# Splitting the transfers of 76-row tiles, and a product behind the sum of squares, in a decoder step on eight cores

## What was changed

Loads of the 76-row tiles `gpf`, `gpm` and `x_own` become two each, one of rows 0 to 63 and one of the other 12. Each store of a block of y becomes two, of the core's own 64 rows and of the sample's 8 rows; the 4 rows of zeros and halo are no longer stored. The counts that are waited for follow. `wo_rows` and `dn_rows` of the last block now stand in `h_rows` and `y_rows`, behind the sum of the squares and ahead of the wait for the root.

```diff
+    ROWS = ((0, OWN), (OWN, M - OWN))
...
             if u == U_UP + 4 * PER_D:
                 sp.wait_ge(wo_evac, 4)
-                sy.dma_start(gpf[:], gpf_d.to_broadcast([M, D])).then_inc(gpf_landed, 16)
+                for a, n in ROWS:
+                    sy.dma_start(gpf[a:a + n, :], gpf_d.to_broadcast([n, D])).then_inc(gpf_landed, 16)
...
         for j in range(NBLK_D):
             sp.wait_ge(y_done, j + 1)
-            sy.dma_start(y_out[:, BLK * j:BLK * (j + 1)], y_sb[:, BLK * j:BLK * (j + 1)]).then_inc(y_stored, 16)
+            for a, b in ((Q0 + HALO, M), (S0, Q0)):
+                sy.dma_start(y_out[a:b, BLK * j:BLK * (j + 1)], y_sb[a:b, BLK * j:BLK * (j + 1)]).then_inc(y_stored, 16)
         for i in range(2):
             sp.wait_ge(hist_stored[i], 32 * (N_UP // 2))
-        sp.wait_ge(y_stored, 16 * NBLK_D)
+        sp.wait_ge(y_stored, 2 * 16 * NBLK_D)
...
         pool.wait_ge(o_ready, 2)
-        pl.dma_start(gpm[:], gpm_d.to_broadcast([M, D])).then_inc(gpm_landed, 16)
-        pl.dma_start(x_own[:], xown).then_inc(res_landed, 16)
+        for a, n in ROWS:
+            pl.dma_start(gpm[a:a + n, :], gpm_d.to_broadcast([n, D])).then_inc(gpm_landed, 16)
+        for a, n in ROWS:
+            pl.dma_start(x_own[a:a + n, :], xown[a:a + n, :]).then_inc(res_landed, 16)
...
         def h_rows():
             dve.wait_ge(wo_sq, 4)
             v.tensor_reduce(st1[:, 0:1], ssq[:], AX.X, ALU.add).then_inc(wo_sum, 1)
+            wo_rows(NBLK_D - 1)
             dve.wait_ge(wo_root, 1)
...
         def y_rows():
             dve.wait_ge(dn_sq, 4)
             v.tensor_reduce(st1[:, 2:3], ssy[:], AX.X, ALU.add).then_inc(dn_sum, 1)
+            dn_rows(NBLK_D - 1)
             dve.wait_ge(dn_root, 1)
...
-        for j in range(NBLK_D):
-            at(last_of(U_WO, j) + HI - j // 3, wo_rows, j)
+        for j in range(NBLK_D - 1):
+            at(last_of(U_WO, j) + HI, wo_rows, j)
         at(HTAIL, h_rows)
...
-        dn_rows(NBLK_D - 1)
         y_rows()
```

More of the change, by code:

```diff
@@ L1032, in wo_rows @@
             dve.wait_ge(wo_sq, j + 1)
-            dve.wait_ge(gpm_landed, 16)
+            dve.wait_ge(gpm_landed, 32)
             c = slice(BLK * j, BLK * (j + 1))
@@ L1042, in h_rows @@
             dve.wait_ge(wo_evac, 4)
-            dve.wait_ge(res_landed, 16)
+            dve.wait_ge(res_landed, 32)
             dve.wait_ge(va_stored, 16)
@@ L1114, in dn_rows @@
             dve.wait_ge(dn_sq, j + 1)
-            dve.wait_ge(gpf_landed, 16)
+            dve.wait_ge(gpf_landed, 32)
             c = slice(BLK * j, BLK * (j + 1))
```

## What the kernel has to compute

```python
def rmsnorm(x, g):
    xf = x.astype(jnp.float32)
    y = xf * lax.rsqrt(jnp.mean(xf * xf, axis=-1, keepdims=True) + EPS)
    return (y * g.astype(jnp.float32)).astype(x.dtype)

def layer(x, conv_hist, attend, lp, lam, lam_init):
    ...
    mix = jnp.concatenate([a_out, b_out.astype(a_out.dtype)], axis=-1) @ lp['w_out']
    h = x + rmsnorm(mix, lp['g_post_mix'])
    up = rmsnorm(h, lp['g_pre_ffn']) @ lp['w_up']
    c, new_hist = causal_dwconv(conv_hist, up, lp['w_conv'], lp['b_conv'])
    gate, val = jnp.split(c, 2, axis=-1)
    y = (jax.nn.gelu(gate) * val) @ lp['w_down']
    return h + rmsnorm(y, lp['g_post_ffn']), k, vb, new_hist, va
```

## Baseline

| | |
|---|---|
| median of 3 runs | 876.87 us (842.23 to 889.21) |
| the profiled execution | 840.37 us |
| its span, slowest core (core 2) | 838.2 us |
| spans of the cores | 826.1 to 838.2 us |
| mean granted clock, core 2 | 0.987 |
| TensorE busy | 778.5 us (93%) |
| VectorE busy | 609.2 us (73%) |
| ScalarE busy | 495.4 us (59%) |
| moved by DMA | 224.07 MB, mean 267 GB/s |
| the chain that ended last | TensorE 49%, DMA 28%, VectorE 14% |

### Profiler output for the unedited kernel

One profiled execution on the slowest core, in us unless ns is written; L12 is line 12 of the kernel. 1 busy time (PEld: TensorE's weight loads), 2 busy tenths in 40 slices (PEclk: granted clock), 3 DMA queues, 4 the chain that ended last, 5 costly groups with the idle time before them and its releaser, 6 DMA issues.

```text
span 838.2 us, 11971 instructions; the slowest of 8 cores (826.1 to 838.2 us)
## 1 busy us (share of the span) xinstructions
PE 778.5 (93%) x4630; PEld 547.4 (65%) x4630; DVE 609.2 (73%) x834; ACT 495.4 (59%) x656; POOL 50.4 (6%) x64
## 2 busy tenths in 40 slices
PE   5999999999999998999899998999999999999994
PEld 5977776899899875766555554655555555665452
DVE  4875454434554445299999998999989999978784
ACT  5944463324232245368587777768677768867672
POOL 0133012200112000010000000000000000000000
PEclk9999999999999999999899999999999999999997
DMA  8848678824655287499999999999999999999981
GB/s 248 263 150 258 222 276 285 293 79 103 162 174 195 86 272 244 157 274 346 341 323 309 331 338 317 341 319 342 324 327 331 329 327 328 331 329 334 326 323 36
DMA packets 64197, 224.07 MB, mean 267 GB/s; under 512 B 8909, under 2 KB 9369, under 8 KB 63913
## 3 DMA queue, kind: packets, MB, share of 16 engines
q1 hardware_dynamic: 59197, 204.97, 74.9%
q0 software_dynamic: 4944, 18.35, 6.8%
HBM read 221.86 MB, written 1.43 MB: 266 GB/s over the span
## 4 chain that ended last, share of the span: by engine, by line
PE 49%; DMA 28%; DVE 14%; ACT 3%; SPq 3%; issue 2%; DVEq 0%; ACTq 0%
DMA out_hist<-up_sb 17%; DMA wraw<-in_wstream 10%; PE pb L1315 8%; PE pb L1317 8%; DVE wl L895 8%; PE pb L1316 8%; PE pb L1206 7%; PE pb L1208 7%; PE pb L1207 7%; DMA xr<-in_xall 1%; ACT wh L613 1%; DVE cvg L1093 1%; PE pb L1401 1%; DVE up_sb L1082 1%; PE pb L1341 1%
## 5 line engine op out<-in xcount | busy, mean ns | idle before, releaser
L895 DVE TENSOR_TENSOR wl<-wraw,wh 128x1024 fp32r<-128x1024 f32 x374 | 444.4, 1221 | 109.4 <-ACT wh L613 107.8
L613 ACT ACTIVATE wh<-wraw 128x1024 fp32r<-128x1024 f32 x374 | 377.8, 1052 | 120.0 <-DMA wraw<-in_wstream 52.5
L1206 PE MATMUL pb<-xh,wh 128*128 128x260 f32 x512 | 149.3, 292 | 12.4 <-DVE xl L880 9.8
L1315 PE MATMUL pb<-wh,hh 128*76 128x512 f32 x352 | 143.3, 407 | 6.0 <-DVE wl L895 4.5
L1207 PE MATMUL pb<-xl,wh 128*128 128x260 f32 x512 | 146.6, 286 | 0.0
L1208 PE MATMUL pb<-xh,wl 128*128 128x260 f32 x512 | 146.4, 286 | 0.0
L1316 PE MATMUL pb<-wh,hl 128*76 128x512 f32 x352 | 139.7, 397 | 0.0
L1317 PE MATMUL pb<-wl,hh 128*76 128x512 f32 x352 | 139.5, 396 | 0.0
L1206 PEld LDWEIGHTS pb<-xh,wh 128*128 128x128 f32 x512 | 98.0, 191 | 18.9 <-issue 13.6
L1207 PEld LDWEIGHTS pb<-xl,wh 128*128 128x128 f32 x512 | 98.4, 192 | 0.0
L1208 PEld LDWEIGHTS pb<-xh,wl 128*128 128x128 f32 x512 | 98.3, 192 | 0.0
(11 more groups left out here) (183 smaller groups left out, 694.6 us busy)
## 6 DMA issues: line engine op xcount, KB each, us to landing
wraw<-in_wstream SPq DMA_DIRECT2D x374, 512.0 KB, 16.5
xr<-in_xall SPq DMA_DIRECT2D x7, 524.0 KB, 14.4
wraw<-in_wstream SPq DMA_DIRECT2D x4, 256.0 KB, 5.8
out_hist<-up_sb SPq DMA_DIRECT2D x44, 4.0 KB
gpm<-in_gpm POOLq DMA_DIRECT2D x1, 608.0 KB, 12.1
x_own<-in_xown POOLq DMA_DIRECT2D x1, 608.0 KB, 15.1
gpf<-in_gpf SPq DMA_DIRECT2D x1, 608.0 KB
out_y<-y_sb SPq DMA_DIRECT2D x4, 152.0 KB
```

What stands on the lines that cost most here:

```text
L613: sc.activation(wh[hi_of[u]][:], wraw[slot_of[u]][:], ACT.Copy).then_inc(w_hi, 1)
L895: v.tensor_tensor(wl[slot_of[u]][:], wraw[slot_of[u]][:], wh[hi_of[u]][:].bitcast(F32), ALU.subtract).then_inc(w_lo, 1)
L1206: mm(out, whi, xhi, start=first, stop=False)
L1315: mm(out, xhi, whi, start=first, stop=False)
```

## On the chip

New time over old: 0.994, so faster.

| | before | after |
|---|---|---|
| median | 842.44 us (6 runs) | 837.04 us (6 runs) |
| ratio, 95% interval | | 0.994 [0.9924, 0.9955] |
| span of the profiled execution, slowest core | 838.2 us | 833.3 us |
| VectorE busy | 609.2 us | 609.2 us |
| moved by DMA | 224.07 MB | 224.04 MB |

The ratio makes 5.1 us of 842.44 (3.8 to 6.4), so the change is a small gain. Left out of the ratio are runs in a slower state, which both kernels have and in which the cores of one die or both are granted a lower TensorE clock (in the run of 868.65 us after the change 0.89 to 0.92 on one die and 0.99 on the other); 876.87 and 889.21 us before the change are such runs.

What follows compares the result with a forecast made beforehand. Bounds: the weight stream, the vector engine's share of each block and, at the end, the stores of y. Terms 4.2 + 0.8 + 2 = 7 us off 842.23 gave 835 us, range 827 to 872.

Steps and rivals of the forecast that it cites:

- The stores on four engines: At the end, stores of 76 rows of y lie on about four of 16 DMA engines, by a share of 0.22.
- The size of that term: At the end, last landing some 2 us after the last issue, four more issues partly hidden: about 4.2 us go.
- The loads: In the middle, gpf's 608 KB load delays the weights by 1.6 to 4 us, about half on the path: 2 us.
- The product behind the sum: The moved product hides the root's round trip: 0.4 us at the end and 0.4 us behind the output projection.
- The other two loads: The loads besides gpf fall in a stage that TensorE fills; no gain was counted for them.
- The rival: Extra queue entries delay weights and small stores behind them, about 8 us over the gains: 850 us; chance of slower 0.06.

## Review

### Why the prediction was right in the sum, and where its steps missed

**The outcome and its cause.** The forecast was 835 us from 842.23 us, a gain of 7 us; the kernel went from 842.44 to 837.04 us, ratio 0.994 [0.9924, 0.9955], so 5.1 us. The main cause is that a transfer of 76 rows is carried by four of the 16 DMA engines, and one split into 64 rows and a rest by more. At the end, stores of 76 rows held the DMA share at 0.24 to 0.26 for 6 us; with 64 and 8 rows the end came 4.29 us behind the last block of y instead of 7.07 us, means of eight cores. With the split stores alone the kernel gained 2.0 us (0.9 to 3.0), with the split loads alone 1.9 us (0.9 to 3.0). The moved product was not timed alone; the timelines show 0.34 us at each of two places. The three make 4.6 us, and the 0.5 us to the whole lie within the intervals.

**The stores on four engines: right.** The forecast read four engines out of a DMA share of 0.22 over 6 us. With the same stores cut into halves of 38 rows, as many stores as in the changed kernel, the share fell to 0.13, two engines, and the end came 13.76 us behind the last block. The packets of the trace show four under way at a time with 76 rows, two with 38 and up to 16 with 64. So the number of rows decides, and not the length of a store. The Trainium skill, "DMA: Bandwidth & Descriptors", section "Why a DMA increments its semaphore by 16 and not by 1", states the rule: the engines of a transfer are the largest number up to 16 that divides its slowest dimension other than 1 on both sides. By it 76 rows give four engines and 38 give two, and the measured shares of 0.25 and 0.13 agree.

**The size of that term: too large.** The forecast took 4.2 us, with the last landing 2 us behind the last issue and the four more issues partly hidden. Measured were 2.8 us. The landing was as assumed (the last issue ends at 831.68 us, the span at 833.3), but the issues were not hidden. The forecast had taken at most 0.6 us each from the 2.47 us of the four stores before, which held pauses: each of those took 0.26 to 0.48 us. In the changed kernel eight took 4.37 us, 0.55 us each, while the four blocks of y took 2.74 us, so the queue ran 2.4 us behind. Without the stores of the 8 sample rows, a ninth of the bytes, the end came 2.66 us behind the last block: the small stores cost 1.6 us of what the spread had won.

**The loads: right in size by luck, wrong in mechanism.** The forecast took 2 us for gpf, from a supply of weights that fell to 244 GB/s behind it and of which the path would see half. (The fall is 0.43 MB in 5 us, and the forecast's 0.5 to 1.5 MB are 1.5 to 4.5 us at 330 GB/s, not 1.6 to 4.) The split loads alone gained 1.9 us, but not over the supply: in the changed kernel the rate still fell to 239 GB/s and only recovered sooner, and in the whole up projection (415 to 700 us) ScalarE waited for weights on no core, before or after. The 26.0 us of its waits that the forecast named lie behind it, in the down projection.

What did change is how long gpf and the small transfers behind it in the same queue take. With 76 rows, mostly four packets of gpf were under way at a time and the load took 11.9 us (mean of eight cores); split, 7.6 us. The two 4 KB stores of the history right behind it had their last packet done 16.2 us after their issue before and 10.1 us after. VectorE waited up to 1.38 us for them on the three slowest cores of the kernel before, and wherever the load was split none of 32 cores waited there. Eight more such loads made the kernel 66 us slower, eight split ones 27 us, and VectorE's waits for the history stores were 63.1 us against 33.5 us on the slowest cores. So a load of 76 rows holds up the small transfers behind it, and VectorE with them. That this wait makes the 1.9 us of the one gpf is not shown: VectorE's waits for history stores over the whole up projection were 9.8 us before and 10.5 us after on the slowest cores, and in the profiled execution with the split loads alone the slowest core took 840.9 us without the wait behind gpf, where the kernel before took 838.2 us with it. The state load beside these stores has the same place in the queue; the profile names the stores, and the runs don't separate the two.

**The product behind the sum: right.** The product of the last block with the gain was moved into the wait for the root, at the end and behind the output projection, with a forecast of 0.8 us. From the start of the last sum of squares to the first block of y it went from 1.93 to 1.59 us on every core, and to the first block of h from 1.93 to 1.59 us on the slowest. That makes 0.68 us in all.

**The other two loads: open.** The forecast put nothing on gpm and x_own, since TensorE fills that stage. They were split together with gpf and not alone, so a part of the 1.9 us may be theirs. The traces show no wait that it could come from: between 355 and 430 us, where these loads stand, no engine waited for a DMA on any core, before or after.

**The rival: right in kind, on the wrong side.** The strongest way to slower was that more queue entries delay the weights and the small stores behind them, to 850 us. One entry more at gpf, with the load spread wider, made those stores land earlier, by 3.5 us on the slowest core. Only at the end, where nothing hides an issue, did the entries cost something: 1.6 us.

### What to carry to other kernels

Look at the DMA share where nothing else runs: a flat 0.25 or 0.13 of 16 engines was here the mark of a row count (76, 38) that keeps engines idle, and a split into rows that spread cost one more issue, 0.55 us. Weigh that issue where it isn't hidden: at the end it took back 1.6 us. In a shared queue, a badly spread load was paid for by the small transfers behind it (16.2 us to their last packet, 10.1 us with the load split), so look for who waits for those, not for the large one. And before a wait that went away is called the gain, add up all waits of its kind: here they were no shorter on the slowest core.

### What the runs showed of the hardware

A store of 2 KB rows ran at 85 to 93 GB/s on four engines and at 45 to 47 GB/s on two, so 21 to 24 GB/s for each engine in both cases. One issue of such a store on SyncE's queue took 0.26 to 0.48 us with 76 rows and 0.48 to 0.57 us with 64 and 8. After VectorE's wait of 9.25 us had left TensorE idle, its granted clock was 0.50, the lower of its two levels (1.2 and 2.4 GHz), in the first window in which it worked again and 0.81 in the next, so the work behind such a wait ran slower too:

```profile
485.00:490.00 5.00, 0.00 (x0) 0.00 (x0) 0.12 (x1) 0.00 (x0) 0.00 (x0) 0.66 0.81 219
490.00:495.00 5.00, 4.32 (x13) 2.77 (x14) 4.96 (x9) 2.27 (x5) 0.00 (x0) 0.50 0.95 322
495.00:500.00 5.00, 5.00 (x19) 3.04 (x18) 4.67 (x8) 4.19 (x6) 0.00 (x0) 0.81 1.02 404
```
